# The tail of a two-block layer kernel, its four products ordered by token groups

## Chip, cores, metric

The kernel runs on one core of a Trainium2 chip. The metric is the device time of one execution in microseconds (us), and less is better. TensorE is also called PE, VectorE DVE, ScalarE ACT, SyncE SP.

## What is computed

The program runs two transformer-like blocks over 256 tokens of width 1024, all in float32. The change concerns only the last lines of the second block: the gated embedding and the final norm.

```python
    gate = jax.nn.sigmoid((rmsnorm(h, norm_ple[i]) @ ple_gate_w[i] + ple_gate_b[i]).astype(jnp.float32))
    h = h + (gate * (p[i] @ ple_w[i]).astype(jnp.float32)).astype(h.dtype)
return rmsnorm(h, norm_final)
```

`rmsnorm(x, g)` is `x * rsqrt(mean(x*x) + 1e-6) * g` over a token's 1024 values. So a token's output can be scaled only when all 1024 of its values are summed up. `p @ ple_w` is ready long before the tail.

## The kernel before, in words

Tokens lie on the 128 partitions, in two groups t = 0 and t = 1 (the first and the second 128 tokens). A row of 1024 values is cut into two halves j of 512. Every float32 product is made of three matmuls on a high and a low part (act_hi, act_lo, w_hi, w_lo). A weight tile of 1024 x 512 arrives in four units of 256 rows; ACT makes the high part of a unit ("round", helper at L1205) and DVE the low part ("cut", L1635), and the cut's semaphore both lets TensorE use the unit and lets SP load the next one.

The order of all work is written out by hand as a list of steps. Every engine walks the same list and does what concerns it, in order: TensorE does ("mm", tile, group, quarter), ACT "round" and the ACT part of "evac", "square" and "rows_out", DVE "cut", "evac" and "square". So the list sets the order inside each engine, and semaphores set it between them. The tail's list is tail_plan (L296 to L307).

The two tiles of the tail are pg0 and pg1, the left and right 512 columns of ple_gate_w. Group g of a tile is token group g. Its product takes four quarters of six matmuls, 24 in all, into its own PSUM bank. Quarters 0 and 1 need weight units 0 and 1, quarters 2 and 3 need units 2 and 3; TensorE waits for a unit only in group 0 of its tile. The second half of the normed activations comes through a transposition, the step ("turn", "n5", (2, 3)), which stands ahead of the quarters 2 and 3. The row's own scale for this product (norm "n5") comes from four Squares on ACT (L1282) and some small operations, and is applied as the product is read.

What happens to a finished product (t, j), in steps that alternate between DVE and ACT:

- evac on DVE, L1803: bank times the token's scale plus bias, into the scratch pg_e (two buffers, by i % 2)
- evac on ACT, L1227: Sigmoid
- evac on DVE, L1806: times p @ ple_w; then L1810: added to the residual res, which increments res_ready
- square_out on ACT, L1303: Square with a sum over the half, in stat
- final_scale on DVE, L2093: res times the final gain, into x_out

For the right half (j = 1) of each token group the row's norm follows: DVE adds the two sums and makes the mean (L2099, L2100), ACT takes logarithm and exponential (L1312, L1313), DVE does one refinement step (L2102 to L2104), and then DVE scales the left half (L2106) while ACT scales the right one (L1319, rows_out). The left half is stored through SP's queue (L630), the right one through ACT's (L1322).

Sigmoid is in another table of ACT than logarithm and exponential. exp_ln_set (L1200) loads the latter's table explicitly, with the load shown at L1202; the load for the Sigmoid is put in by the compiler and shown at L1227. In square_out the explicit load stands behind the Square for i = 2 and ahead of everything for i = 3. PIECES (L351) gives the order (0, 0), (1, 0), (0, 1), (1, 1) of (t, j).

Of the kernel before, what the change touches and what calls it, by code (L numbers as in the profile page):

```python
# [21 lines left out]
ACT = mybir.ActivationFunctionType  # L22
# [6 lines left out]
TT = T // P  # L29
NC = 512  # L30
# [266 lines left out]
def tail_plan():  # L297
    cuts = lambda n, js: [(kind, n, j) for j in js for kind in ("round", "cut")]
    p = Plan([("last", "b", 0, 0), ("last", "b", 0, 1)] + cuts("pg0", (2, 3))
             + [("last", "b", 1, 0), ("turn", "n5", (0, 1)), ("last", "b", 1, 1)] + cuts("pg1", (0, 1))  # L300
             + [("mm", "pg0", 0, 0), ("mm", "pg0", 0, 1), ("turn", "n5", (2, 3)), ("mm", "pg0", 1, 0),
                ("mm", "pg0", 1, 1), ("norm", "n5")] + cuts("pg1", (2, 3))
             + [("mm", "pg0", 0, 2), ("mm", "pg0", 0, 3), ("evac", "pg0", 0), ("square", 0),
                ("mm", "pg0", 1, 2), ("mm", "pg0", 1, 3), ("evac", "pg0", 1), ("square", 1)])
    for g in range(2):
        p.steps += p.group("pg1", g) + [("evac", "pg1", g), ("square", 2 + g), ("rows_out", g)]
    return p.steps  # L307


# [39 lines left out]
SQ_AT = {n: i for i, n in enumerate(["n0", "n1", "n2", "n3", "n4", "n5"])}  # L349
RES_AT = {"n2": 0, "n3": 4, "n4": 8, "n5": 12, "out": 16}  # L350
PIECES = [(t, j) for j in range(2) for t in range(TT)]  # L351

QK_BLOCKS = (tuple(zip(range(4), (7, 6, 4, 5))), ((4, 7), (5, 6)))
SCALED_LATER = ("n3", "n4", "n5")
# [5 lines left out]
def build(nc, a, out):  # L360
    with ExitStack() as ctx:
# [829 lines left out]
        def _(act):  # L1191
# [29 lines left out]
            def evac(n, g):  # L1221
                kind, which = group_kinds(n)[g]
                e, _ = EVAC[n, g]
                if n in ("pg0", "pg1"):
                    i = 2 * int(n[2]) + which
                    act.wait_ge(evac_dve, EVAC[n, g][1])
                    act.activation(pg_e[:, i % 2], pg_e[:, i % 2], ACT.Sigmoid).then_inc(pg_sig, 1)  # L1227
                    return
                if n in ("wbg0", "wbg1"):
                    pair = 2 * int(n[3]) + which  # L1230
                    act.wait_ge(y_ready, pair + 1)
                    hi_part(act_hi[:, 2 * pair:2 * pair + 2, 0:T], gg_t[:, 2 * pair:2 * pair + 2, :]).then_inc(y_hi, 1)
                    return
                if e != "act":
                    return
                bank = psum[GROUP_AT[n, g] % 4]
                pair_view = bank[:, :].rearrange("p (b t) -> p b t", b=2)
                act.wait_ge(group_done, GROUP_AT[n, g] + 1)
                scale = 1.0
                i = bank[:, :]  # L1240
                if kind == "fin":
                    r = GT_TILES.index(int(n[3:]))
                    o = rows[:, r // 2, (r % 2) * NC:(r % 2 + 1) * NC]
                elif kind == "lr":
                    o, i = lr_x[0:2 * RANK, :], bank[0:2 * RANK, :]
                elif n == "gk" and kind == "a":
                    o = gk_ctx[:, which - 2, :]
                elif n in ("gk", "gq", "mq", "mk"):
                    o = {"gk": gk_x, "gq": gq_x, "mq": mq_t, "mk": mk_t}[n][:, 2 * which:2 * which + 2, :]
                    i = pair_view  # L1250
                    scale = QK_SCALE if n == "gq" else 1.0
                elif n in ("gv0", "gv1"):
                    if (n, g) == ("gv0", 0):
                        act.wait_ge(masks_ready, 1)
                    o = gv[:, which, int(n[2]) * NC:(int(n[2]) + 1) * NC]
                elif n == "kv":
                    o = kv[:, which, :]
                elif n in ("ga0", "ga1", "gg0", "gg1"):
                    if n == "gg0" and which == 0:
                        act.wait_ge(gomul_done, 1)  # L1260
                    if n == "ga0" and which == 0:
                        act.wait_ge(gs_kd, GH)
                    o, i = gate_of(n)[:, 2 * which:2 * which + 2, :], pair_view
                elif n == "pw":
                    t, j = which
                    o = pw_out[:, t, j * NC:(j + 1) * NC]
                else:
                    target = {"aq": q_in, "go": go_x, "mv": mv, "mo": mo}[n[:2]]
                    if n[0] == "m":
                        act.wait_ge(mr_ready, 1)  # L1270
                        scale = stat[:, 2, which:which + 1]
                    o = target[:, which, int(n[2]) * NC:(int(n[2]) + 1) * NC]
                act.activation(o, i, ACT.Copy, scale=scale).then_inc(evac_act, 1)  # L1273
# [20 lines left out]

            def square_out(i):

                t, j = PIECES[i]
                if i == 3:
                    exp_ln_set()
                act.wait_ge(res_ready, RES_AT["out"] + i + 1)  # L1300
                if i == 0:
                    act.wait_ge(var_ready, STAT_AT["n5"] + 1)
                ins = act.activation(junk[:, i % 2 * NC:(i % 2 + 1) * NC], res[:, t, j * NC:(j + 1) * NC],  # L1303
                                     ACT.Square, accum_out=stat[:, 4, 2 * t + j:2 * t + j + 1])
                if i == 1:
                    chain(ins)
                elif i >= 2:
                    ins.then_inc(sq_out, 1)
                    if i == 2:
                        exp_ln_set()  # L1310
                    act.wait_ge(var_out, t + 1)
                    chain(act.activation(stat[:, 3, t:t + 1], stat[:, 5, t:t + 1], ACT.Ln))  # L1312
                    act.activation(stat[:, 6, t:t + 1], stat[:, 3, t:t + 1], ACT.Exp,  # L1313
                                   scale=-0.5).then_inc(guess_out, 1)

            def rows_out(t):

# [307 lines left out]
        def _(dve):  # L1625
# [132 lines left out]
            def evac(n, g):  # L1758
# [15 lines left out]
                elif n[:3] == "wbg":  # L1774
                    k = 4 * int(n[3]) + 2 * which
                    y = gg_t[:, k:k + 2, :]
                    dve.wait_ge(sig_ready, SIGMOIDS.index("gg" + n[3]) + 1)
                    if (n, g) == ("wbg0", 0):
                        dve.wait_ge(evac_dve, EVAC["wba1", 1][1])
                    dve.tensor_tensor(y, pair_view, y, ALU.mult).then_inc(evac_dve, 1)  # L1780
                    dve.wait_ge(evac_dve, count)
                    dve.tensor_tensor(y, y, ga_half[int(n[3])][:, 2 * which:2 * which + 2, :], ALU.add).then_inc(y_ready, 1)
                    dve.wait_ge(y_hi, k // 2 + 1)
                    lo_part(act_lo[:, k:k + 2, 0:T], y, act_hi[:, k:k + 2, 0:T]).then_inc(y_lo, 1)
                elif n[:2] == "wo":
                    half = slice(int(n[2]) * NC, (int(n[2]) + 1) * NC)
                    dve.tensor_tensor(tmp[:, which], bank[:, :], rows[:, 0, half], ALU.mult).then_inc(evac_dve, 1)
                    dve.wait_ge(evac_dve, count)
                    dve.wait_ge(x_again, 16)
                    add_res(which, half, tmp[:, which])  # L1790
                elif n[:3] == "wmo":
                    half = slice(int(n[3]) * NC, (int(n[3]) + 1) * NC)
                    dve.tensor_tensor(res[:, which, half], res[:, which, half], bank[:, :],
                                      ALU.add).then_inc(evac_dve, 1)
                    dve.wait_ge(evac_dve, count)
                    dve.tensor_copy(stat[:, 7, 14:15], res[:, which, half][:, 0:1]).then_inc(res_ready, 1)
                else:
                    j = int(n[2])
                    half, i = slice(j * NC, (j + 1) * NC), 2 * j + which
                    e_ = pg_e[:, i % 2]  # L1800
                    if i == 0:
                        dve.wait_ge(late_in, 32)
                    dve.scalar_tensor_tensor(out=e_, in0=bank[:, :], scalar=stat[:, 6, which:which + 1],  # L1803
                                             in1=bias_row[:, half], op0=ALU.mult, op1=ALU.add).then_inc(evac_dve, 1)
                    dve.wait_ge(pg_sig, i + 1)
                    chain(dve.tensor_tensor(e_, e_, pw_out[:, which, half], ALU.mult))  # L1806
                    add_res(which, half, e_)
# [277 lines left out]

            def final_scale(i):

                t, j = PIECES[i]
                half = slice(j * NC, (j + 1) * NC)
                if i == 0:  # L2090
                    dve.wait_ge(late_in, 32)
# [281 lines left out]
```

## Time and profile before

| | |
|---|---|
| median of 3 runs | 935.88 us |
| lowest, highest | 935.75, 937.12 us |
| the profiled execution's own time | 935.87 us |
| its span | 934.1 us |
| mean granted clock of TensorE | 0.995 |
| PE busy | 908.6 us, 97% |
| DVE busy | 621.8 us, 67% |
| ACT busy | 481.8 us, 52% |

The span is the time from the first to the last recorded event of one execution; 1.77 us of the run's own time lie around it. Times in the timeline, in the chain and in the windows count from the start of the span. A line number names a line of the kernel, and for the helpers (L1205, L1635, L676) the tile names tell which call it is.

### The profile page before, as it was taken

Reading aid. Unit: us, or ns where it says so; the run is one execution under the profiler, and the core shown is the slowest. Engines: PE = TensorE matmul, PEld = TensorE weight load, DVE = VectorE, ACT = ScalarE, POOL = GpSimd, SP = SyncE. Lnnn points to the kernel's source line nnn. Section 1 sums busy time; section 2 is a strip of 40 time slices with the busy share of each in tenths; the row PEclk is TensorE's granted clock in tenths of the full one; section 3 lists DMA queues with packets and bytes.
Section 4 is the critical chain, followed back from the end, with each engine's and each line's share of the span. In section 5 each row is a group of like instructions: output and inputs, shape, how many; then the busy total and the mean of one; then the engine's idle time right before and its main releaser. Section 6 shows DMA issues by size and latency. Waiting matters only on the chain.

```text
span 934.1 us, 14938 instructions
## 1 busy us (share of the span) xinstructions
PE 908.6 (97%) x5540; PEld 787.7 (84%) x5540; DVE 621.8 (67%) x977; ACT 481.8 (52%) x761; POOL 9.7 (1%) x21
## 2 busy tenths in 40 slices
PE   7999999999999999999999999999999999999994
PEld 2778888887789999889999998887888999999983
DVE  1748779769777978876545557756667755444575
ACT  4645555655656556464444444444644744444554
POOL 0200000000000000000000000000000000000000
PEclk9999999999999999999999999999999999999998
DMA  9936222325446777636555557254434665555521
GB/s 362 330 119 207 68 68 90 93 94 171 129 146 213 257 241 249 210 137 218 199 182 180 180 180 270 93 178 136 136 112 157 213 230 195 204 193 181 180 91 45
DMA packets 45346, 162.02 MB, mean 173 GB/s; under 512 B 5615, under 2 KB 5759, under 8 KB 45296
## 3 DMA queue, kind: packets, MB, share of 16 engines
q1 hardware_dynamic: 42896, 155.73, 49.4%
q0 software_dynamic: 1264, 3.89, 1.4%
q10 hardware_dynamic: 1136, 1.70, 0.5%
q8 instruction: 35, 0.57, 0.2%
q14 instruction: 15, 0.12, 0.0%
HBM read 160.25 MB, written 1.05 MB: 173 GB/s over the span
## 4 chain that ended last, share of the span: by engine, by line
PE 83%; DVE 8%; DMA 3%; ACT 3%; issue 1%; SPq 0%; ACTq 0%; DVEq 0%
PE bank L676 70%; DVE w_lo L1635 3%; DMA raw<-in_early 2%; PE bank L836 2%; PE bank L919 1%; DMA arena<-in_early 1%; PE bank L1108 1%; PE bank L826 1%; PE bank L934 1%; PE bank L939 1%; PE bank L843 1%; PE bank L793 1%; DMA raw<-in_stream 1%; ACT w_hi L1205 1%; PE bank L857 1%
## 5 line engine op out<-in xcount | busy, mean ns | idle before, releaser
L1635 DVE TENSOR_TENSOR w_lo<-raw,w_hi 128x1024 fp32r<-128x1024 f32 x244 | 287.8, 1220 | 169.2 <-ACT w_hi L1205 168.6
L1205 ACT ACTIVATE w_hi<-raw 128x1024 fp32r<-128x1024 f32 x244 | 244.5, 1051 | 188.0 <-PE bank L676 161.2
L676 PE MATMUL bank<-act_lo,w_hi 128*128 128x256 f32 x896 | 257.9, 288 | 2.0 <-DVE act_lo L1635 1.2
L676 PE MATMUL bank<-act_hi,w_lo 128*128 128x256 f32 x896 | 253.4, 283 | 0.0
L676 PE MATMUL bank<-act_hi,w_hi 128*128 128x256 f32 x896 | 253.4, 283 | 0.0
L676 PE MATMUL bank<-w_hi,act_lo 128*128 128x512 f32 x592 | 239.0, 404 | 0.1
L676 PE MATMUL bank<-w_hi,act_hi 128*128 128x512 f32 x592 | 231.1, 390 | 0.0
L676 PE MATMUL bank<-w_lo,act_hi 128*128 128x512 f32 x592 | 230.8, 390 | 0.0
L676 PEld LDWEIGHTS bank<-act_lo,w_hi 128*128 128x128 f32 x896 | 171.7, 192 | 5.7 <-DVE act_lo L1635 2.0
L676 PEld LDWEIGHTS bank<-act_hi,w_hi 128*128 128x128 f32 x896 | 171.8, 192 | 1.4 <-issue 0.7
L676 PEld LDWEIGHTS bank<-act_hi,w_lo 128*128 128x128 f32 x896 | 171.7, 192 | 0.0
L676 PEld LDWEIGHTS bank<-w_lo,act_hi 128*128 128x128 f32 x592 | 111.1, 188 | 23.8
L676 PEld LDWEIGHTS bank<-w_hi,act_lo 128*128 128x128 f32 x592 | 111.4, 188 | 23.0 <-issue 1.9
L676 PEld LDWEIGHTS bank<-w_hi,act_hi 128*128 128x128 f32 x592 | 111.5, 188 | 20.8 <-issue 0.7
L1635 DVE TENSOR_TENSOR act_lo<-arena,act_hi 128x512 fp32r<-128x512 f32 x68 | 44.3, 688 | 9.2 <-ACT act_hi L1205 8.4
L1665 DVE SCALAR_TENSOR_TENSOR small<-raw,silu_c,small 128x512 f32<-128x512 f32 x56 | 42.0, 750 | 5.5 <-DMA raw<-in_stream 3.6
L1205 ACT ACTIVATE act_hi<-arena 128x512 fp32r<-128x512 f32 x36 | 21.8, 633 | 40.6 <-DVE arena L1746 26.4
L1273 ACT ACTIVATE arena<-bank 128x512 f32<-128x512 f32 x42 | 24.6, 596 | 29.9 <-PE bank L676 29.9
L1406 ACT ACTIVATE arena<-arena 128x256 f32<-128x256 f32 x64 | 24.1, 426 | 21.7 <-DVE arena L1978 19.3
L1985 DVE TENSOR_TENSOR arena<-arena 128x512 f32<-128x512 f32 x32 | 22.0, 688 | 9.8 <-ACT arena L1406 9.7
L1349 ACT ACTIVATE arena<-bank,stat,mg 128x512 f32<-128x512 f32 x16 | 12.5, 780 | 26.0 <-DVE stat L1899 26.0
L836 PEld LDWEIGHTS bank<-arena 128*128 128x128 f32 x128 | 16.3, 191 | 8.4 <-issue 4.3
(243 smaller groups left out, 787.5 us busy)
## 6 DMA issues: line engine op xcount, KB each, us to landing
raw<-in_stream SPq DMA_DIRECT2D x278, 512.0 KB, 4.4
arena<-in_early SPq DMA_DIRECT2D x12, 512.0 KB, 10.1
raw<-in_early SPq DMA_DIRECT2D x4, 512.0 KB, 15.3
res<-in_x ACTq DMA_DIRECT2D x1, 1024.0 KB, 9.0
arena<-in_ctx SPq DMA_DIRECT2D x1, 1024.0 KB, 14.2
res<-in_x POOLq DMA_DIRECT2D x1, 1024.0 KB, 8.1
arena<-in_norm_final POOLq DMA_DIRECT2D x1, 512.0 KB, 4.1
arena<-in_ple_b POOLq DMA_DIRECT2D x1, 512.0 KB, 4.9
```

The lines of the kernel that those rows point to most:

```text
L676: last = pe.matmul(o, left, right, start=start and m == 0, stop=stop and m == 2, skip_group_check=shared)
L793: last = pe.transpose(psum[4 + b][:, k * P:(k + 1) * P], source[:, t, c:c + P], ident)
L826: pe.matmul(psum[4 + i % 2][:, :], q_t[:, h, t * P:(t + 1) * P], k_t[:, h // (QH // KVH), :], start=True, stop=True).then_inc(score_done, 1)
L836: last = pe.matmul(psum[7][:, t * P:(t + 1) * P], kv[:, c, c0:c0 + HD], prob_t[:, c, :], start=(c == 0), stop=(c == 3))
L843: last = pe.transpose(psum[6][:, c * P:(c + 1) * P], prob[:, j % 3, c * P:(c + 1) * P], ident)
L1205: return act.activation(o, i, ACT.Copy)
L1273: act.activation(o, i, ACT.Copy, scale=scale).then_inc(evac_act, 1)
L1349: act.activation(prob[:, i % 3, :], psum[4 + i % 2][:, :], ACT.Exp, bias=stat[:, 0, i:i + 1], scale=q_scale[:, 0, at:at + 1], accum_out=st ...
L1406: ins = act.activation(gx_z[k % 3][:, m].rearrange("p (n h t) -> p n h t", h=2, t=LEVELS[k % N_LVL]), crossed(gx_d[k % 2], m, LEVELS[k % N ...
L1635: return dve.tensor_tensor(o, x, hi.bitcast(F32), ALU.subtract)
L1665: ins = dve.scalar_tensor_tensor(out=ada_sum, in0=w, scalar=c, in1=ada_sum, op0=ALU.mult, op1=ALU.add)
L1985: dve.tensor_tensor(gx_z[k % 3], gx_z[k % 3], keys_queries(h), ALU.mult).then_inc(lv_z, 1)
```

## The change

TensorE now makes the first tokens' products with both tiles (pg0, then pg1), and after them the second tokens' two. The finished pieces are taken in the order (0, 0), (0, 1), (1, 0), (1, 1), the new list OUT_PIECES. The first row's norm, scaling and store follow its right half, ahead of the second tokens' pieces. In square_out the explicit table load now stands, for both rows, behind the wait for res_ready and ahead of the Square of the right half.

```diff
@@ -298,12 +298,13 @@
-             + [("mm", "pg0", 0, 0), ("mm", "pg0", 0, 1), ("turn", "n5", (2, 3)), ("mm", "pg0", 1, 0),
-                ("mm", "pg0", 1, 1), ("norm", "n5")] + cuts("pg1", (2, 3))
+             + [("mm", "pg0", 0, 0), ("mm", "pg0", 0, 1), ("turn", "n5", (2, 3)), ("mm", "pg1", 0, 0), ("mm", "pg1", 0, 1),
+                ("norm", "n5")] + cuts("pg1", (2, 3))
              + [("mm", "pg0", 0, 2), ("mm", "pg0", 0, 3), ("evac", "pg0", 0), ("square", 0),
-                ("mm", "pg0", 1, 2), ("mm", "pg0", 1, 3), ("evac", "pg0", 1), ("square", 1)])
-    for g in range(2):
-        p.steps += p.group("pg1", g) + [("evac", "pg1", g), ("square", 2 + g), ("rows_out", g)]
+                ("mm", "pg1", 0, 2), ("mm", "pg1", 0, 3), ("evac", "pg1", 0), ("square", 1), ("rows_out", 0)])
+    for n in ("pg0", "pg1"):
+        p.steps += p.group(n, 1) + [("evac", n, 1), ("square", 2 + int(n[2]))]
+    p.steps.append(("rows_out", 1))
     return p.steps
@@ -349,6 +350,7 @@
 PIECES = [(t, j) for j in range(2) for t in range(TT)]
+OUT_PIECES = [(t, j) for t in range(TT) for j in range(2)]
@@ -1222,7 +1224,7 @@
-                    i = 2 * int(n[2]) + which
+                    i = OUT_PIECES.index((which, int(n[2])))
@@ -1294,24 +1296,21 @@
             def square_out(i):
 
-                t, j = PIECES[i]
-                if i == 3:
-                    exp_ln_set()
+                t, j = OUT_PIECES[i]
                 act.wait_ge(res_ready, RES_AT["out"] + i + 1)
                 if i == 0:
                     act.wait_ge(var_ready, STAT_AT["n5"] + 1)
+                if j == 1:
+                    exp_ln_set()
                 ins = act.activation(junk[:, i % 2 * NC:(i % 2 + 1) * NC], res[:, t, j * NC:(j + 1) * NC],
                                      ACT.Square, accum_out=stat[:, 4, 2 * t + j:2 * t + j + 1])
-                if i == 1:
+                if j == 0:
                     chain(ins)
-                elif i >= 2:
-                    ins.then_inc(sq_out, 1)
-                    if i == 2:
-                        exp_ln_set()
-                    act.wait_ge(var_out, t + 1)
-                    chain(act.activation(stat[:, 3, t:t + 1], stat[:, 5, t:t + 1], ACT.Ln))
-                    act.activation(stat[:, 6, t:t + 1], stat[:, 3, t:t + 1], ACT.Exp,
-                                   scale=-0.5).then_inc(guess_out, 1)
+                    return
+                ins.then_inc(sq_out, 1)
+                act.wait_ge(var_out, t + 1)
+                chain(act.activation(stat[:, 3, t:t + 1], stat[:, 5, t:t + 1], ACT.Ln))
+                act.activation(stat[:, 6, t:t + 1], stat[:, 3, t:t + 1], ACT.Exp, scale=-0.5).then_inc(guess_out, 1)
@@ -1796,7 +1795,7 @@
-                    half, i = slice(j * NC, (j + 1) * NC), 2 * j + which
+                    half, i = slice(j * NC, (j + 1) * NC), OUT_PIECES.index((which, j))
@@ -2085,7 +2084,7 @@
             def final_scale(i):
 
-                t, j = PIECES[i]
+                t, j = OUT_PIECES[i]
```

## Rows read from the trace of the kernel before

**Rows 1.** The page: busy time and share of the span; shares of the last chain.
```profile
PE 908.6 (97%) x5540; PEld 787.7 (84%) x5540; DVE 621.8 (67%) x977; ACT 481.8 (52%) x761; POOL 9.7 (1%) x21
...
PE 83%; DVE 8%; DMA 3%; ACT 3%; issue 1%; SPq 0%; ACTq 0%; DVEq 0%
```

**Rows 2.** Windows of the end: stretch, busy of each engine, clock, DMA share, GB/s.
```profile
core 0: us, PE busy (x) PEld busy (x) DVE busy (x) ACT busy (x) POOL busy (x), PEclk, DMA share, GB/s
...
921.00:923.00 2.00, 0.03 (x1) 0.00 (x0) 0.50 (x4) 1.77 (x4) 0.00 (x0) 1.00 0.00 0
923.00:925.00 2.00, 0.00 (x0) 0.00 (x0) 1.59 (x5) 1.04 (x2) 0.00 (x0) 1.00 0.04 12
925.00:927.00 2.00, 0.00 (x0) 0.00 (x0) 0.36 (x1) 1.97 (x3) 0.00 (x0) 0.50 0.66 250
```

**Rows 3.** Timeline of PE: start us, us, engine, line, operation, [idle before <-releaser].
```profile
901.73 0.48 PE L676 MATMUL bank<-w_hi,act_lo 128*128 128x512 f32 x1
...
907.26 0.39 PE L676 MATMUL bank<-w_hi,act_lo 128*128 128x512 f32 x1
...
920.64 0.39 PE L676 MATMUL bank<-w_lo,act_hi 128*128 128x512 f32 x1
```

**Rows 4.** Timeline of DVE: the cuts of pg1's four units, two a row.
```profile
898.72 2.35 DVE L1635 TENSOR_TENSOR w_lo<-raw,w_hi 128x1024 fp32r<-128x1024 f32 x2
...
908.04 2.36 DVE L1635 TENSOR_TENSOR w_lo<-raw,w_hi 128x1024 fp32r<-128x1024 f32 x2 [0.26 <-ACT w_hi L1205]
```

**Rows 5.** The last chain about 909: start us, us, what.
```profile
909.19 1.22 DVE w_lo L1635
```

**Rows 6.** Timeline of DVE and ACT over the first pieces.
```profile
908.91 1.28 ACT L1227 ACT_TABLE_LOAD   x1
...
910.32 0.74 DVE L1803 SCALAR_TENSOR_TENSOR arena<-bank,stat,arena 128x512 f32<-128x512 f32 x1
...
913.22 0.63 ACT L1303 ACTIVATE arena<-res 128x512 f32<-128x512 f32 x1 [1.48 <-DVE res L1810]
...
913.89 0.74 DVE L1803 SCALAR_TENSOR_TENSOR arena<-bank,stat,arena 128x512 f32<-128x512 f32 x1
...
916.79 0.64 ACT L1303 ACTIVATE arena<-res 128x512 f32<-128x512 f32 x1 [1.49 <-DVE res L1810]
...
917.40 0.74 DVE L1803 SCALAR_TENSOR_TENSOR arena<-bank,stat,arena 128x512 f32<-128x512 f32 x1
```

**Rows 7.** The last chain from 920 on, ACT's pieces of it.
```profile
920.36 0.72 ACT arena L1303 x2
921.10 1.28 ACT L1202
922.39 0.21 ACT stat L1312
...
923.55 0.73 ACT arena L1319
924.30 0.35 ACTq L1322
...
924.68 1.28 ACT L1227
925.98 0.64 ACT arena L1227
...
928.09 0.73 ACT arena L1303 x2
...
930.46 0.72 ACT arena L1319
```

**Rows 8.** Timeline of DVE and ACT beside that chain.
```profile
921.18 0.16 DVE L2099 TENSOR_TENSOR stat<-stat 128x1 f32<-128x1 f32 x1
...
923.95 0.74 DVE L1803 SCALAR_TENSOR_TENSOR arena<-bank,stat,arena 128x512 f32<-128x512 f32 x1
...
926.62 1.28 ACT L1202 ACT_TABLE_LOAD   x1
```

## The prediction

> **What bounds the kernel now.** I read the page first. TensorE is busy for 97% of the span, and the chain that ended last lies on it for 83% [rows 1]. That holds for the kernel as a whole, and the change touches only its end. So I went to the stretches of the last 15 us: TensorE's work stops at 921.0, while the span runs on to 934.1, with DVE and ACT busy for only part of each stretch [rows 2]. What sets the end is therefore read from the timelines and the chain after about 907, not from the shares.
>
> There the four products of the tail (call them pieces: first or second tokens, left half pg0 or right half pg1) are finished by a ladder of DVE and ACT steps: bias (DVE L1803), Sigmoid (ACT L1227), product (DVE L1806), addition (DVE L1810), and then the Square (ACT L1303) beside the gain product (DVE L2093). The ladder is already behind TensorE. The last half of piece 1 begins at 907.26 and the last of the remaining 60 matmuls at 920.64 [rows 3], so a matmul takes (920.64 - 907.26) / 59 = 0.227 us, and piece 0 (whose last matmul stands just ahead of 907.26) is complete at about 907.4, piece 1 (12 matmuls on) at 910.2, piece 2 at 915.6, piece 3 at 921.0. DVE takes them at 910.32, 913.89, 917.40 and 923.95 [rows 6, 8]: 2.9, 3.6, 1.8 and 2.9 us later. Before piece 0, DVE is held by the two cuts of pg1's last units until 910.40 [rows 4, 5]. From there on each rung waits for the other engine, and TensorE is off the path. The reader is to see that these 20.14 us, from 910.32 to the last scaling at 930.46 [rows 6, 7], are a sum of rungs.
>
> The rungs of before, from the starts in rows 6 to 8: piece 0 takes 3.57 (910.32 to 913.89), piece 1 takes 3.51 (to 917.40), piece 2 up to its Square 2.96 (to 920.36), the first row's norm 3.19 (Square 920.36 to scaling 923.55), 0.40 until DVE has piece 3 (923.95), piece 3 up to its Square 4.14 (928.09), the second row's norm 2.37 (to 930.46). Behind it the stores take 3.64 to the end of the span. The sum is 20.14.
>
> Three table loads of 1.28 us stand in there. Row 0's (L1202, 921.10) follows the Square; DVE's first two small operations run under it (L2099 at 921.18) [rows 8], so it costs 3.19 - 2.37 = 0.82. The Sigmoid's return load (L1227, 924.68) is bare: it is what makes piece 3 take 4.14 where the others take 2.90 to 2.96 [rows 6, 7]. The second row's load (L1202) runs at 926.62, under DVE's product and addition, which end just before the Square at 928.09 [rows 7, 8]: it costs nothing.
>
> **The change, part by part.**
>
> *The order of the products on TensorE.* The same matmuls run. pg1's first half for the first tokens takes the place at 901.73; it needs pg1's units 0 and 1, which DVE has cut by 898.72 + 2.35 = 901.07 [rows 3, 4], so nothing waits. Its second half takes the place at 907.26 and needs unit 2, which is cut only when DVE begins the next cut, at 909.19, and unit 3 at 910.40 [rows 4, 5]. TensorE is in order, so a stall of 909.2 - 907.3 = 1.9 us is added, and behind it are queued all remaining 60 matmuls. Piece 1 is then complete at about 912.2, piece 2 at 917.7, piece 3 at 923.1. The ladder asks for them at 913.89 and, by the sums below, at 920.86 and 925.61. All have 1.7 to 3.2 us of room, so the stall costs nothing as long as that cover stays; without it up to 1.9. The clock: after TensorE's last work at 921.0 the granted clock still reads 1.00 in 921 to 925 and 0.50 after that [rows 2], so an idle of 1.9 us is well inside what left it at full speed.
>
> *The order of the pieces on DVE and ACT.* Piece 0 as before: 3.57. Piece 1 is now the first tokens' right half; bias at 913.89, addition done and Square possible 2.90 later, at 916.79, as in rows 6.
>
> *The table load.* The new code puts the load of the logarithm's set behind the wait for the sum and ahead of the Square, for both rows. ACT is in order, so this load begins when the addition is done, 916.79, and the Square follows at 916.79 + 1.30 = 918.09. What a load behind a wait costs, the trace does not show: no explicit load of before has a wait in front of it. The lower bound is nothing, if the load runs ahead while only the Square is held; the Sigmoid's first load did that, at 908.91, with its Sigmoid released over 2 us later by the bias step that began at 910.32 [rows 6]. But that one was put in for the activation, and its wait stood with the activation; here the wait stands ahead of the load in the program. The upper bound I take from the nearest rows as twice a load, 2.56, should the engine have to restart. I take 1.28 plus 0.02 to start, the value of the bare load at 924.68 to 925.98 [rows 7].
>
> Beside this value stands a rule: the Trainium skill (ScalarE: Activation LUTs, What ACT_TABLE_LOAD costs) adds a drain of about 1.38 us to each switch of set, some 2.66 us in all. The rows do not bear it out: Square and its read-out end at 921.08, the load starts at 921.10 and the logarithm at 922.39 [rows 7].
>
> *The first row's norm and its store.* From Square to scaling it now takes 2.37, the value of the second row in before, whose load was already done: 918.09 + 2.37 = 920.46. DVE is free for piece 2 at + 0.40, 920.86. The row's two stores are issued 3.1 us earlier, onto queues that are empty; nobody waits for them but the end.
>
> *Piece 2.* It now comes behind a row's norm and so inherits piece 3's bare Sigmoid load: the issue of ACT's store and then 1.28. So 4.14 from bias to Square, 925.00, and 0.61 more until DVE has bias 3 (as 916.79 to 917.40 [rows 6]): 925.61.
>
> *Piece 3 and the second row.* 2.90 to the end of the addition, 928.51; the load, bare now, 1.30, 929.81; the norm 2.37, 932.18. The stores 3.64, as in before: 935.82.
>
> The sum is 3.57 + 2.90 + 1.30 + 2.37 + 0.40 + 4.14 + 0.61 + 2.90 + 1.30 + 2.37 = 21.86, against 20.14: + 1.72 us. Of this + 1.30 is the second row's load coming out of its cover, and + 0.46 the small DVE operations that ran under the first row's; the rest is rounding. No rung is removed: store and norm of the first row were already ahead of piece 3. Moving the first row ahead of piece 2 would shorten the end only if DVE had been idle waiting for TensorE, and it was not. The profiled run took 935.87 us with a span of 934.1, 1.77 around it, and is the median of the runs (935.88) to 0.01. Forecast: 935.87 + 1.72 = 937.6.
>
> **Rivals.**
>
> *The loads are not held.* If the load runs ahead of its wait as at 908.91 [rows 6], both lie under DVE's product and addition (925.98 + 0.64 = 926.62 to 928.09 is 1.47 us between the Sigmoid's end and the Square, against 1.28 [rows 7]). Then 2 x 1.30 go from the sum: 1.72 - 2.60 = - 0.88, 935.0. For it: the row at 908.91. Against it: program order. Chance 0.10.
>
> *A held load costs more (slower).* ACT sits empty in front of both loads, which it does before no explicit load in the trace. At the upper bound of 2.56 each, two loads add 2 x 1.28: 937.6 + 2.6 = 940.2. It decides from about 0.1 us of extra cost per load, since the forecast lies only 0.15 under the bound for slower. Against it: 921.10, 924.68 and 926.62 all take 1.28 with no gap behind. Chance 0.05. By the skill's drain, taken for these two loads alone, it would be 937.6 + 2 x 1.38 = 940.4.
>
> *The stall costs TensorE its clock (slower).* At half the clock the 60 matmuls after 909.2 take 0.454 each, the last piece is complete at 909.2 + 27.2 + 0.3 = 936.7, and its ladder (2.90 + 1.30 + 2.37 + 3.64) ends at 946.9: 948.7 with the 1.77. It decides as soon as the clock falls anywhere before the last piece. Against it: the clock stayed full through an idle longer than this one [rows 2]. Chance 0.02.
>
> *The change pays after all (faster).* The least that can stand behind TensorE is the last piece's ladder, 923.1 + 2.90 + 2.37 + 3.64 = 932.0, or 933.8 with the 1.77. To reach it both L1202 loads must be unheld (935.0) and the Sigmoid's load must be covered as well, 4.14 - 2.96 = 1.18 less: 935.0 - 1.2 = 933.8. For the second, ACT's store would have to be issued without holding the load back, and the row at 924.30 to 924.68 shows the opposite [rows 7]. Chance 0.03.
>
> **Numbers.** The forecast itself has 0.80. Its spread is small, as the rungs repeat to 0.05 us: 937.2 to 938.3 with the scatter of single runs. About 0.2% (1.87 us) is what a measurement of this kernel can tell from no change; 937.75 is that bound, and the forecast lies just inside it. I give the forecast 0.57 inside and 0.23 beyond, the unheld loads go to the same side, the two slow rivals to slower: faster 0.03, same 0.67, slower 0.30. The range reaches down to the unheld loads and up a little over the forecast's own spread: 934.8 to 938.6, leaving out the slow rivals and the gain.
>
> **What would show it.** TensorE idle for 1.9 us at 907.3, released by DVE's cut; bias steps at 910.3, 913.9, 920.9 and 925.6, none of them with TensorE as releaser; two L1202 loads right behind additions, each with a Square right behind it; a Sigmoid load near 921.6; last scaling near 932.2. The forecast is wrong if a load starts before the addition ends, if a bias step waits for TensorE, or if the clock reads under 1.00 before 923.

## The result, and the profile after

| | before | after |
|---|---|---|
| median of the runs | 935.85 us (10 runs, 935.59 to 937.12) | 938.14 us (10 runs, 937.76 to 939.23) |
| profiled execution, span | 934.1 us | 936.3 us |
| ratio, 95% interval | | 1.0022, 1.0014 to 1.003 |

The changed kernel is slower by 2.3 us, with an interval of 1.3 to 2.8 us. The forecast was 937.6. It lay 0.15 us below 937.75, the bound that the prediction set between "no change" and "slower", and the measured median lies 0.4 us above it.

First the page of the changed kernel: busy shares and the shares of its last chain, the counterpart of [rows 1].

```profile
PE 909.1 (97%) x5540; PEld 789.1 (84%) x5540; DVE 621.6 (66%) x977; ACT 481.8 (51%) x761; POOL 9.7 (1%) x21
...
PE 79%; DVE 10%; ACT 4%; DMA 4%; issue 2%; SPq 0%; ACTq 0%; DVEq 0%
```

Busy times are the same to half a microsecond: no work was added, only places changed. The next fence is the last chain of the changed kernel (start, duration, what), the counterpart of [rows 6, 7].

```profile
910.78 0.67 DVE arena L1802
...
914.36 0.76 DVE arena L1802
...
916.60 0.70 DVE res L1809
917.30 0.01 issue
917.32 1.28 ACT L1204
918.60 0.01 issue
918.61 0.73 ACT arena L1305 x2
...
920.98 0.73 ACT arena L1318
...
921.74 0.35 ACTq L1321
...
922.12 1.28 ACT L1229
...
923.41 0.64 ACT arena L1229
...
928.37 0.70 DVE res L1809
929.07 0.01 issue
929.08 1.28 ACT L1204
930.36 0.01 issue
930.37 0.73 ACT arena L1305 x2
...
932.74 0.72 ACT arena L1318
```

All three table loads now stand in the chain as whole pieces of 1.28 us: the one at 917.32 and the one at 929.08 each between an addition (L1809) and a Square (L1305), the Sigmoid's at 922.12 behind ACT's store. In before the last row's load stood beside the chain [rows 8]. The ladder, from the first bias step (910.70 in the timeline; the chain counts it from 910.78, where the cut ahead of it ends) to the last scaling (932.74), takes 22.04 us, where before takes 20.14.

| rung | forecast | after |
|---|---|---|
| piece 0 | 3.57 | 3.66 |
| piece 1 to the end of its addition | 2.90 | 2.96 |
| load to Square | 1.30 | 1.29 |
| norm of the first row | 2.37 | 2.37 |
| until DVE has piece 2 | 0.40 | 0.40 |
| piece 2 to its Square, until piece 3 | 4.14 + 0.61 | 4.15 + 0.61 |
| piece 3 to the end of its addition | 2.90 | 2.94 |
| load to Square | 1.30 | 1.29 |
| norm of the second row | 2.37 | 2.37 |
| sum | 21.86 | 22.04 |

From the last scaling to the end of the span it is 936.3 - 932.74 = 3.56 (forecast 3.64), and the first bias step stands 0.38 later than in before. So of the 2.2 us between the two spans, 1.90 is ladder, 0.38 lies ahead of it, and 0.08 comes back behind it.

Two things in this profile were not forecast. TensorE's timeline and clock around the stall (windows: stretch, busy of each engine, clock, DMA share, GB/s):

```profile
907.42 0.39 PE L678 MATMUL bank<-w_lo,act_hi 128*128 128x512 f32 x1
909.70 0.50 PE L678 MATMUL bank<-w_hi,act_lo 128*128 128x512 f32 x1 [1.90 <-DVE w_lo L1634]
...
910.89 0.63 PE L678 MATMUL bank<-w_hi,act_hi 128*128 128x512 f32 x1
911.32 0.63 PE L678 MATMUL bank<-w_lo,act_hi 128*128 128x512 f32 x1
...
913.88 0.44 PE L678 MATMUL bank<-w_lo,act_hi 128*128 128x512 f32 x1
```

```profile
909.00:911.00 2.00, 1.30 (x5) 1.06 (x6) 2.00 (x3) 1.55 (x2) 0.00 (x0) 0.89 0.00 0
911.00:913.00 2.00, 2.00 (x6) 1.55 (x5) 1.27 (x3) 0.63 (x1) 0.00 (x0) 0.50 0.03 8
913.00:915.00 2.00, 2.00 (x8) 1.60 (x7) 1.89 (x3) 0.72 (x2) 0.00 (x0) 0.76 0.00 0
```

The stall is there as worked out, 1.90 us, released by the cut of pg1's third unit. But about a microsecond after the restart the clock went from 2.4 to 1.2 GHz, and stayed there for 3 us: the matmuls start 0.43 us apart instead of 0.23. Piece 1 was complete at 913.88 + 0.44 = 914.32 and not at 912.6, so the room of 1.7 us was gone, and its bias step at 914.36 is 0.09 late. That is the one rung in which TensorE touched the ladder. That the clock fell because of the stall is not shown by this profile alone; the runs without the stall and with a longer one, below, bear on it. The other thing is the 0.38 us ahead of the ladder.

### The profile page after: what moved, and what is told of

Its sections match the earlier page's. It is cut to its first block, busy times and chain, and to the rows that moved or that the text cites. A ratio compares the mean times of both kernels' runs of the same rounds, so it can differ in the third digit from the quotient of the medians.

```text
span 936.3 us, 14939 instructions
## 1 busy us (share of the span) xinstructions
PE 909.1 (97%) x5540; PEld 789.1 (84%) x5540; DVE 621.6 (66%) x977; ACT 481.8 (51%) x761; POOL 9.7 (1%) x21
## 4 chain that ended last, share of the span: by engine, by line
PE 79%; DVE 10%; ACT 4%; DMA 4%; issue 2%; SPq 0%; ACTq 0%; DVEq 0%
PE bank L678 66%; DVE w_lo L1634 4%; DMA raw<-in_early 2%; PE bank L838 2%; PE bank L921 1%; DMA arena<-in_early 1%; DMA raw<-in_stream 1%; ACT w_hi L1207 1%; PE bank L1110 1%; PE bank L828 1%; PE bank L936 1%; PE bank L941 1%; PE bank L845 1%; ACT act_hi L1207 1%; DVE act_lo L1634 1%
```

## Experiments

The theory: the time is the ladder, and what the change adds to it is the two explicit loads that are held behind a wait. The rivals: the stall and the clock of TensorE; a cost of the new order itself; something ahead of the tail. Each kernel's ladder is read from its profile, because single runs of one kernel spread over 1 to 3 us, and those of before on one chip from 935.4 to 941.1.

**The changed kernel again.**

> The changed kernel itself, beside the others on one chip. If its 2.3 us over before belong to the kernel, it stands at 938.1 again, with runs spread over more than 1 us. If 0.4 to 0.5 us of them (what the profile shows lying ahead of the tail, first bias step at 910.70 and not 910.32) were that chip or that profile, it stands at 937.6 to 937.8 and its first bias step is at 910.3.

Measured: 938.75 us against 936.31 for before on that chip, ratio 1.0024 (1.0014 to 1.0034). The timeline of DVE has the first two bias steps and the last scaling:

```profile
911.41 0.74 DVE L1802 SCALAR_TENSOR_TENSOR arena<-bank,stat,arena 128x512 f32<-128x512 f32 x1
...
914.98 0.74 DVE L1802 SCALAR_TENSOR_TENSOR arena<-bank,stat,arena 128x512 f32<-128x512 f32 x1
...
933.36 0.49 DVE L2105 TENSOR_SCALAR arena<-arena,stat 128x512 f32<-128x512 f32 x1
```

The ladder is 21.95. In this profile the stall of 1.9 us is there and the clock stays at 1.00, and piece 0's rung is 3.57 again. The 0.38 us did not vanish but grew to 1.09, on a chip whose runs of before spread from 935.2 to 937.8 us. The first branch came out in its difference, 2.4 us over before with runs spread over 2.0 us; the second did not, as the first bias step moved later and not back to 910.3.

**Loads ahead of the wait.** In the changed kernel:

```diff
                 t, j = OUT_PIECES[i]
+                if j == 1:
+                    exp_ln_set()
                 act.wait_ge(res_ready, RES_AT["out"] + i + 1)
                 if i == 0:
                     act.wait_ge(var_ready, STAT_AT["n5"] + 1)
-                if j == 1:
-                    exp_ln_set()
```

> The changed kernel with the explicit table load ahead of the wait in both rows. Theory of the held loads: both L1202-type loads (1.28 us each, at 917.3 and 929.1 in the changed kernel) go under DVE's product and addition. 2.6 us less on the ladder; but TensorE, late by its stall and its low clock, finishes the last piece only at 925.2, and DVE would now want it at 924.8, so 0.4 come back: 938.1 - 2.2 = 935.9, the last bias step released by TensorE. Rival, that the time came from the stall and the clock and not from the loads: no change, 938.1.

Measured: 936.35 us, ratio to before 1.0002 (0.9993 to 1.0011), so 2.4 us less than the changed kernel beside it. ACT's timeline:

```profile
915.28 0.63 ACT L1229 ACTIVATE arena<-arena 128x512 f32<-128x512 f32 x1 [0.80 <-DVE arena L1802]
915.93 1.28 ACT L1204 ACT_TABLE_LOAD   x1
...
917.39 0.63 ACT L1305 ACTIVATE arena<-res 128x512 f32<-128x512 f32 x1 [0.18 <-DVE res L1809]
...
926.40 1.28 ACT L1204 ACT_TABLE_LOAD   x1
...
927.87 0.63 ACT L1305 ACTIVATE arena<-res 128x512 f32<-128x512 f32 x1 [0.18 <-DVE res L1809]
```

The load starts right behind the Sigmoid and ends before the Square is released; ACT still waits 0.18 us for the addition. The first bias step and the last scaling:

```profile
910.86 0.74 DVE L1802 SCALAR_TENSOR_TENSOR arena<-bank,stat,arena 128x512 f32<-128x512 f32 x1
...
930.24 0.48 DVE L2105 TENSOR_SCALAR arena<-arena,stat 128x512 f32<-128x512 f32 x1
```

The ladder is 930.24 - 910.86 = 19.38, 2.57 less than the changed kernel's 21.95: the two held loads, and nothing else. The 0.4 us that TensorE was to give back did not come, because the clock did not fall in this profile and its last matmul started at 923.39.

**No stall.** In the changed kernel, two quarters of the second tokens' pg0 fill the place:

```diff
+                ("mm", "pg0", 1, 0), ("mm", "pg0", 1, 1),
                 ("mm", "pg1", 0, 2), ("mm", "pg1", 0, 3), ("evac", "pg1", 0), ("square", 1), ("rows_out", 0)])
     for n in ("pg0", "pg1"):
-        p.steps += p.group(n, 1) + [("evac", n, 1), ("square", 2 + int(n[2]))]
+        p.steps += p.group(n, 1)[2 * (n == "pg0"):] + [("evac", n, 1), ("square", 2 + int(n[2]))]
```

> The changed kernel with two quarters of the second tokens' pg0 product put ahead of pg1's second half, so that TensorE has work until DVE's cut is made. Theory, that stall and clock lie almost wholly beside the ladder: no idle time of TensorE at 907 to 910, clock 1.00, last matmul at about 921.3, and 0.1 to 0.2 us less: 938.0. Rival, that stall and clock are what lies over the forecast and what spreads the runs: 937.6 or less, with all runs within 0.5 us.

Measured: 938.51 us, ratio 1.0027 (1.0018 to 1.0036). TensorE has no idle time from 900 on, its clock reads 1.00, its last matmul starts at 921.43, and the ladder is 933.05 - 911.12 = 21.93. Against 21.95 that is nothing: at full clock the stall lay wholly beside the ladder. The runs spread no less than with it, 937.6 to 939.9, so the spread does not come from this stall. Whether the clock has a part in it elsewhere stays open: the three longest of these runs have a mean granted clock of 0.992 or 0.993, the three shortest 0.994, and the two longest runs of before, 939.91 and 941.10, have 0.992 and 0.991 beside 0.993 to 0.996 for the others on their chip.

**The kernel before, one load held.**

```diff
-                if i == 3:
-                    exp_ln_set()
                 act.wait_ge(res_ready, RES_AT["out"] + i + 1)
+                if i == 3:
+                    exp_ln_set()
```

> The kernel before, with only the second row's table load moved behind its wait (one line). Theory of the held load: the load runs from the end of the addition to the Square, 1.30 us more, 935.9 + 1.3 = 937.15, nothing else changed. If a held load cost twice as much, 938.5; if the load ran ahead of its wait, 935.9.

Measured: 937.75 us, ratio 1.0015 (1.0006 to 1.0024), 1.4 us over before. Its last load:

```profile
928.74 1.28 ACT L1202 ACT_TABLE_LOAD   x1 [1.48 <-DVE res L1810]
```

and the last scaling on DVE:

```profile
932.40 0.48 DVE L2106 TENSOR_SCALAR arena<-arena,stat 128x512 f32<-128x512 f32 x1
```

The load starts only when the addition has released it, after 1.48 us of idle ACT. The ladder is 932.40 - 910.97 = 21.43, 1.29 over before's 20.14. So a load behind a wait is held, and costs its own 1.28 us and no more.

**The kernel before, timed as a changed one.**

> The kernel before, timed as if it were a changed one. The five profiles taken so far all have their first bias step 0.4 to 1.1 us later than the profile of before, in code that is the same up to there, and their medians lie 0.2 to 0.8 us above what their ladders (first bias step to last scaling) say. If that is scatter of the runs, this kernel shows a ratio of 1.000 within its interval and a first bias step somewhere between 910.3 and 911.4. If its median also stands 0.4 us or more above the runs of before, the way of timing adds it.

Measured: 936.56 against 936.12 us, ratio 1.0004 (0.9992 to 1.0015). Ladder 931.75 - 911.60 = 20.15, the same as in the first profile to 0.01; but the first bias step stands 1.28 us later. So the place where the ladder begins shifts from run to run in the kernel before too. The lists of TensorE's waits, of the first profile of before and of this one, show where a part of it lies:

```profile
PE bank L793 <- DVE arena L1713: 0.7, 1, 0.7
```

```profile
PE bank L793 <- DVE arena L1713: 1.9, 1, 1.9
```

This wait stands far ahead of the tail, at about 406 us, ahead of the first block's MLP, and takes 1.2 of the 1.28 us. Over all twelve profiles, the changed kernel's three (1.1 to 1.3) among them, the two earliest ladders (910.03, 910.32) have it at 0.7 and the two latest (911.60, 911.73) at 1.9 and 1.8; in between it does not order them (1.1 with 911.41, 1.5 with 910.97), so it is a part and not the whole. What makes it vary was not tried.

**Both edits together.** Loads ahead of the wait and no stall.

> The new order with both edits: loads ahead of the wait and no stall of TensorE. Theory: the ladder is that of the loads-ahead kernel, 19.4 us, since the stall lay beside it: 0.8 under before's 20.14, so 0.8 us faster than before (or 0.4, if the unexplained 0.4 is real), clock 1.00 throughout. Rival, that the order by token groups has a cost of its own besides the loads: ladder over 20.1.

Measured: 936.16 against 936.12 us, ratio 0.9992 (0.9979 to 1.0004); ladder 930.59 - 911.20 = 19.39, 0.75 under before. The order by token groups has no cost of its own; with its loads covered it is slightly shorter on the ladder, because the first row's load (0.82 in before) is covered as well. In the time of the runs this cannot be told from before (the forecast was 0.8 us faster).

**The Sigmoid's load early.** The kernel just named, and in square_out behind the first row's exponential:

```diff
+                if t == 0:
+                    act.preload_act_table_set("sigmoid_and_others")
```

> The kernel with loads ahead and no stall, and the Sigmoid's return load issued right behind the first row's exponential instead of behind ACT's store. Theory: ACT scales the right half 0.6 later, but the Sigmoid of piece 2 follows the store's issue directly, 0.7 us earlier than with the bare load: ladder 19.4 - 0.7 = 18.7, 1.5 us faster than before (or 1.1). Rival, that the store's issue and the scaling hold it back as long as the load did: ladder 19.4.

Measured: 934.94 us, ratio 0.9981 (0.997 to 0.9993).

```profile
919.93 1.28 ACT L1316 ACT_TABLE_LOAD   x1
...
921.98 0.35 ACTq L1324 DMA_DIRECT2D out<-arena  x1
...
922.37 0.63 ACT L1230 ACTIVATE arena<-arena 128x512 f32<-128x512 f32 x1 [0.43 <-ACT arena L1321]
```

The Sigmoid follows the issue of the store directly. The ladder is 930.41 - 911.73 = 18.68, 0.71 less, as worked out.

**One switch only.** The kernel before, with the Ln and Exp of both rows behind the last Square and one set of small operations for both; the DVE side moves alike, with columns 0:TT in place of t:t + 1:

```diff
-        p.steps += p.group("pg1", g) + [("evac", "pg1", g), ("square", 2 + g), ("rows_out", g)]
+        p.steps += p.group("pg1", g) + [("evac", "pg1", g), ("square", 2 + g)]
+    p.steps += [("rows_out", 0), ("rows_out", 1)]
...
-                    if i == 2:
-                        exp_ln_set()
-                    act.wait_ge(var_out, t + 1)
+                if i == 3:
+                    act.wait_ge(var_out, 1)
+                    chain(act.activation(stat[:, 3, 0:TT], stat[:, 5, 0:TT], ACT.Ln))
```

> The kernel before with the first row's norm moved behind the last piece, both rows normed by one set of small operations, so that the table is switched only once, under DVE's last product and addition. That is the opposite of the change. Theory, that what counts is the number of rungs between the first bias step and the last scaling, and not how early the first row is stored: 3.19 + 0.40 of the first row's norm and 1.2 of the Sigmoid's load leave the ladder, one small operation of 0.2 joins, TensorE's end at 921.0 adds 0.1, and a second scaling and store on ACT 1.1 behind it: first bias to last start of a scaling about 16.3 + 0.7, stores of 1 MB together about 1.3 longer than of half of it; 2.5 us faster than before. Rival, that an early first store matters: the end waits for 1 MB of stores, no faster than before.

Measured: 933.58 against 936.12 us, ratio 0.9967 (0.9957 to 0.9978): 2.5 us less, as forecast, and the fastest of all. Its chain and the end of its ACT timeline:

```profile
921.02 0.69 DVE arena L2092
...
921.71 0.76 DVE arena L1802
...
924.61 0.73 ACT arena L1304 x2
...
927.10 0.73 ACT arena L1318
...
927.85 0.35 ACTq L1321
...
928.25 0.72 ACT arena L1318
```

```profile
923.14 1.28 ACT L1203 ACT_TABLE_LOAD   x1
```

The one load runs under DVE's last product and addition. From the first bias step at 910.98 to the first scaling it is 16.12 us; the span ends at 932.1, 5.0 after that, where the others take 3.6, since the scalings and stores of both rows stand there. Its last bias step comes right when TensorE is done (last matmul started at 921.28): here TensorE is about as late as DVE at the last piece, which it is in no other of these kernels. This is the opposite of the change, and issuing the first row's store on ACT 16.87 us behind the first bias step, where the changed kernel does it after 11.04, costs less than the rungs that it saves. The gain is not all table loads: 0.82 and about 1.2 are the first row's load and the Sigmoid's, and 2.37 + 0.40 are the first row's norm and DVE's scaling, which no longer stand between the pieces. The run changes both together and does not part them.

**The stall doubled.** In the changed kernel, on TensorE ahead of pg1's third quarter:

```diff
+                    if (n, g, q) == ("pg1", 0, 2):
+                        pe.wait_ge(evac_dve, EVAC["pg0", 0][1])
```

> The changed kernel with one more wait on TensorE: pg1's second half for the first tokens starts only when the first bias step is done, so that the stall of 1.9 us grows to about 4.5 us (907.8 to 912.2 on the scale of the second profile of the changed kernel, whose first bias step starts at 911.41). Theory, that the stall lies beside the ladder as long as the clock stays: the half product of 2.9 us ends at 915.1 where DVE asks for it at 915.0, the last product at 925.9 where DVE asks at 926.8: 0.2 us more than the changed kernel at most. Rival, that the longer idle time takes the clock down (it fell in one of three profiles with the 1.9 us stall, 1 us after the restart and for 3 us): with 12 matmuls at 0.43 to 0.45 us piece 1 comes at 917.4 and the whole ladder behind it 2 to 2.5 us later: 940 to 941, clock under 1.00 in 912 to 917.

Measured: 939.63 against 936.03 us, ratio 1.0044 (1.003 to 1.0058). Timeline of PE and of DVE, and the clock:

```profile
910.83 0.66 PE L678 MATMUL bank<-w_hi,act_lo 128*128 128x512 f32 x1 [3.69 <-DVE arena L1804]
911.29 0.63 PE L678 MATMUL bank<-w_hi,act_hi 128*128 128x512 f32 x1
...
914.27 0.46 PE L678 MATMUL bank<-w_lo,act_hi 128*128 128x512 f32 x1
...
915.04 0.39 PE L678 MATMUL bank<-w_lo,act_hi 128*128 128x512 f32 x1
```

```profile
910.03 0.74 DVE L1804 SCALAR_TENSOR_TENSOR arena<-bank,stat,arena 128x512 f32<-128x512 f32 x1
...
915.47 0.75 DVE L1804 SCALAR_TENSOR_TENSOR arena<-bank,stat,arena 128x512 f32<-128x512 f32 x1 [1.78 <-PE bank L678]
```

```profile
911.00:913.00 2.00, 2.00 (x6) 1.51 (x7) 1.39 (x3) 0.52 (x2) 0.00 (x0) 0.50 0.03 8
913.00:915.00 2.00, 2.00 (x7) 1.62 (x6) 0.69 (x1) 0.64 (x2) 0.00 (x0) 0.65 0.00 0
```

The rival held in its mechanism, with a median 0.4 us under the 940 to 941 that it gave. The stall grew to 3.69 us, not to 4.5. After it the matmuls start at half clock at once; the half product takes 4.6 us (910.83 to 915.43) instead of 2.9, and the bias step comes at 915.47 instead of 910.03 + 3.57 = 913.60. The ladder is 933.83 - 910.03 = 23.80, 1.85 over 21.95. Of that, 1.7 is the clock (4.6 - 2.9) and the rest, between 0.1 and 0.2, the idle time itself.

**One more profile of the changed kernel.**

> One more profile of the changed kernel, for the clock alone: at the same stall of 1.9 us it fell to 0.50 for about 3 us in one profile and stayed at 1.00 in two. If it falls here too, piece 1's bias step follows the first by more than 3.57 us; if not, by 3.57.

Measured: one run of 938.74 us. The stall is again 1.9 us, the clock 1.00 throughout, piece 1's bias step at 914.94, 3.57 behind the first, ladder 933.30 - 911.37 = 21.93. So the clock fell in one of four profiles with a stall of 1.9 us (three of the changed kernel, one with loads ahead). In the seven profiles without a stall there it read 1.00 from 905 until TensorE's last matmul. Together with the longer stall, where it fell at once, that speaks for the stall as the cause; what decides whether 1.9 us takes the clock down stays open.

## Why the prediction was right, and where it was not

- *TensorE is off the path, the ladder sets the end.* Right at full clock: the first two bias steps of the changed kernel come 3.57 apart, with or without the stall. In the profile with the low clock they came 3.66 apart.
- *The second row's load comes out of its cover, + 1.30, and the first row's covered 0.46 is lost.* Right and shown alone: + 1.29 with that one line in the kernel before, - 2.57 with both loads put back under cover.
- *A held load costs what a bare one does.* Right: in the four kernels that hold a load, it takes 1.28 and the Square starts 1.29 or 1.30 behind its start. Both rivals on this term, unheld and dearer, are out. The drain that the Trainium skill (ScalarE: Activation LUTs, What ACT_TABLE_LOAD costs) adds to a switch does not show here either: the addition ends at 929.07, the load starts at 929.08, and the Square at 930.37. There ACT had been idle for 1.47 us ahead of the load; with loads ahead of the wait it had not, and the Sigmoid ends at 915.91 with the load at 915.93.
- *The early store and the order bring nothing.* Right: with loads covered the new order is 0.75 shorter on the ladder, which is the load and not the store.
- *A stall of 1.9 us that costs nothing.* The stall was right. The step that failed is the one on the clock, "an idle of 1.9 us is well inside what left it at full speed". It was read from the idle end of the kernel [rows 2], where the clock reads 1.00 for 4 us after the last matmul. Behind the same stall it fell to 0.50 in one profile of four, and took all of piece 1's room. The prediction had put that room at 1.7; at full clock it measured 1.5 (in the second profile piece 1 is complete at 913.45 and asked for at 914.98). On the path the low clock cost 0.09 in that profile, because the room was just enough, and that it was is luck. The prediction's own sign of being wrong, a clock "under 1.00 before 923", was there in that profile. The rival on it was priced for a clock that stays low to the end, and was to decide "as soon as the clock falls anywhere before the last piece"; the clock came back after 3 us and decided nothing.
- *The size.* 1.72 was forecast; the ladder grew by 1.90 in that profile and by 1.81 with full clock, as pieces 1 and 3 took 0.03 to 0.06 more than the 2.90 that was put for each. Before's own piece 2 already took 2.96, so that term was sized from the shorter of two rows. In the profiled execution the rest lies ahead of the tail (0.38), where kernels with the same code differ by as much. The interval of the ratio, 1.3 to 2.8 us, holds both. Whether a small part of it belongs to the new kernels stays open: against before, the medians of all kernels tried lie between 0.1 below and 0.8 above what their ladders say, mostly above, and before itself, timed in their place, lies 0.4 above; for all but the one with loads ahead alone (0.65 at most faster by its interval, 0.76 by its ladder) the ladder is inside the interval.
- *Gaining after all.* The prediction held that the Sigmoid's load could be covered only if ACT's store were issued without holding it. The run with that load early shows another place for it, ahead of ACT's scaling, worth 0.71 on the ladder.
- *The chances.* No change had 0.67 and slower 0.30. With a forecast 0.15 us from the bound, and runs that shift by over 1 us ahead of the tail, this was too firm on one side. It is in part luck, too, that the median fell inside the range of 934.8 to 938.6: timed again, the same kernel stood at 938.75, beside a before that was 0.5 higher.

## What to carry to other kernels

Moving a finished part ahead to store it early brought nothing here, because the engines that finish it, DVE and ACT in turn, set the pace and were not idle waiting for TensorE. A row normed between two pieces brings two table loads with it, into the logarithm's set and back, in both kernels. Count the table loads on ACT and ask for each one what runs beside it: an explicit load goes ahead of the wait, right behind the last use of the old table, and here gathering the work of one table, with the norms that need it, paid even though a store came 5.8 us later.

A reordering on an in-order engine has to be walked through for what each new neighbour needs. A short stall of TensorE can have a second price, its clock: here some 3 us at half speed, 1.5 to 1.7 us late for the half product behind it. The room behind the stall must hold that too.

## What the runs showed of the hardware

- TensorE's clock fell to half, a microsecond after the restart, behind a stall of 1.9 us in one profile of four, for 3 us; after a stall of 3.7 us it was low from the first matmul on, for 3.5 us (910.83 to 914.3). At the end of the kernel before it read 1.00 for 4 us without any work [rows 2]. So a gap of the same length can be free or not.
- A load put in for a Sigmoid runs ahead of the Sigmoid's wait [rows 6]; an explicit load with a wait in front of it is held by it, and took 1.28 us in every case. With no wait in front, the same load ran under DVE's product and addition and cost nothing.
- The same code up to the tail began its ladder between 910.0 and 911.7 us in twelve profiles; the ladder itself repeated to 0.02 us where the clock was full.
